# The first up-projection block on tokens not yet normalised

### Which function is being tuned?

```python
out, ... = mixer(h, ...)                                # ends in o @ w_out
x = x + g1 * out
h = rmsnorm(x, norm2_g) * (1 + sc2) + sh2
x = x + g2 * conv_ffn(h, w_up, conv_w, conv_b, w_down)

def rmsnorm(x, g):
    return x * lax.rsqrt(jnp.mean(x * x, axis=-1, keepdims=True) + EPS) * g

def conv_ffn(h, w_up, conv_w, conv_b, w_down):
    u = h @ w_up                                        # 1024 -> 5632
    up = jnp.pad(u, ((0, 0), (1, 1), (0, 0)))
    u = up[:, :-2] * conv_w[0] + up[:, 1:-1] * conv_w[1] + up[:, 2:] * conv_w[2] + conv_b
    gate, val = jnp.split(u, 2, axis=-1)
    return (jax.nn.silu(gate) * val) @ w_down
```

### Which lines change?

Block 0 of the up-projection reads `h0`, the new tokens times the gain but without the inverse norm and without the shift; the shift stands in two further columns beside the 148 tokens (150 = `W0`). The sums are taken after the third of its slices, into the other accumulator. When block 0 is read out, its 148 columns are multiplied by the inverse norm, and the extra column is added per channel, both masked at the edge column. The splits of the last three early weight pairs move in between. Blocks 1 to 10 still read `h2`.

```diff
+W0 = OWN + 2
...
-            for k in range(KT):
-                pe.wait_ge(squared, k + 1)
-                mm = pe.matmul(banks[0][:, 0, 0:OWN], keep["ones"][:, :], sq[:, k, :], start=(k == 0), stop=(k == KT - 1))
-            mm.then_inc(summed, 1)
-
-            for b in range(U):
+            def sums():
+                for k in range(KT):
+                    pe.wait_ge(squared, k + 1)
+                    if k == 0:
+                        pe.wait_ge(x1_done, KT)
+                    mm = pe.matmul(banks[1][:, 0, 0:OWN], keep["ones"][:, :], sq[:, k, :], start=(k == 0), stop=(k == KT - 1))
+                mm.then_inc(summed, 1)
+
+            def first_up():
+                pe.wait_ge(x1_done, HALF)
+                pe.wait_ge(h0_lo, 1)
+                for k in range(KT):
+                    i = UP_AT + k
+                    pe.wait_ge(h0_lo, k + 2)
+                    if whole(i):
+                        raw = w.wait_raw(pe, ("w", i))
+                        pe.wait_ge(h0_whole_set, WHOLE.index(k) + 2)
+                        for c in range(4):
+                            mm = pe.matmul(banks[0][:, c, 0:W0], raw[:, c * P:(c + 1) * P], h0_whole[:, WHOLE.index(k), :], start=False, stop=(k == KT - 1))
+                    else:
+                        w.wait_low(pe, i)
+                        for c in range(4):
+                            mm = pair(pe, banks[0][:, c, 0:2 * W0], w.parts(i, slice(c * P, c * P + P)), h0[:, k, :, :], k == 0, False)
+                    mm.then_inc(w.released, 1)
+                    if k == 2:
+                        sums()
+
+            first_up()
+            for b in range(1, U):
...
@@ ScalarE
+            def high_h0(k):
+                act.wait_ge(x1_done, k + 1)
+                act.activation(h0[:, k, 0, 0:OWN], x1[:, k, :], ACT.Identity, scale=gain[:, k:k + 1]).then_inc(h0_hi, 1)
+                if k in WHOLE:
+                    act.activation(h0_whole[:, WHOLE.index(k), 0:OWN], x1[:, k, :], ACT.Identity, scale=gain[:, k:k + 1]).then_inc(h0_whole_set, 1)
...
             w.late_act(act, EARLY[:6])
             for k in range(HALF):
+                high_h0(k)
                 square(k)
             act.preload_act_table_set(LOG_AND_EXP)
             for k in range(HALF, KT):
+                high_h0(k)
                 square(k)
+            w.late_act(act, EARLY[6:8])
             act.wait_ge(summed, 1)
...
-            w.late_act(act, EARLY[6:])
+                if k == 3:
+                    w.late_act(act, EARLY[8:])
...
@@ VectorE
+            def low_h0(k):
+                dve.wait_ge(x1_done, k + 1)
+                dve.wait_ge(h0_hi, k + 1)
+                dve.scalar_tensor_tensor(out=h0[:, k, 1, 0:OWN], in0=x1[:, k, :], scalar=gain[:, k:k + 1], in1=h0[:, k, 0, 0:OWN].bitcast(F32),
+                                         op0=ALU.mult, op1=ALU.subtract).then_inc(h0_lo, 1)
...
             gated(x1, range(4), banks[0], G1, x1_done, xo)
+            for k in range(HALF):
+                low_h0(k)
             w.late_low(dve, EARLY[4:6])
-            gated_by_columns(x1, banks[1], G1, x1_done, xo, x1_cols, OUT_AT + 2 * KT)
+            gated_by_columns(x1, banks[1], G1, x1_done, xo, x1_cols, OUT_AT + 2 * KT, low_h0)
             dve.wait_ge(x1_done, KT)
             dve.wait_ge(rstd_done, 1)
+            dve.tensor_tensor(rstd_inside[:, :], rstd[:, :], inside[:, :], ALU.mult)
...
                 if k:
                     low_h2(k - 1)
+                if k in (2, 4, 6):
+                    w.late_low(dve, [EARLY[5 + k // 2]])
             low_h2(KT - 1)
-            w.late_low(dve, EARLY[6:])
...
+                if b == 0:
+                    link.wait(dve.tensor_tensor(u_wide[:, :, :], banks[0][:, :, 0:W0], lows[0][:, :, :], ALU.add))
+                    every = rstd_inside[:, :].rearrange("p (a n) -> p a n", a=1).to_broadcast([P, 4, OWN])
+                    link.wait(dve.tensor_tensor(u[0], u[0], every, ALU.mult))
+                    for c in range(4):
+                        op = dve.scalar_tensor_tensor(out=u[0][:, c, :], in0=inside[:, :], scalar=u_wide[:, c, OWN:OWN + 1], in1=u[0][:, c, :],
+                                                      op0=ALU.mult, op1=ALU.add)
+                    op.then_inc(u_done, 1)
+                    return
```

More of the change, by code:

```diff
@@ L1626, in finish @@
         h2 = sb("fi_h2", [P, KT, 2, OWN], F32R)
-        lows = [sb(f"fi_lows{j}", [P, 4, OWN]) for j in range(2)]
-        u = [sb(f"fi_u{j}", [P, 4, OWN]) for j in range(2)]
+        lows = [sb(f"fi_lows{j}", [P, 4, W0]) for j in range(2)]
+        u_wide = sb("fi_u0", [P, 4, W0])
+        u = [u_wide[:, :, 0:OWN], sb("fi_u1", [P, 4, OWN])[:, :, :]]
         conv = [sb(f"fi_conv{j}", [P, 4, OWN]) for j in range(2)]
@@ L1632, in finish @@
         g = sb("fi_g", [P, FT, 2, OWN], F32R)
+        h0 = g[:, FT - 9:, :, :].rearrange("p f a n -> p (f a n)")[:, 0:KT * 2 * W0].rearrange("p (k a n) -> p k a n", k=KT, a=2)
+        h0_whole = sb("fi_h0_whole", [P, len(WHOLE), W0])
+        inside = sb("fi_inside", [P, OWN])
+        rstd_inside = sb("fi_rstd_inside", [P, OWN])
         banks = [ctx.enter_context(nc.psum_tensor(f"fi_acc{j}", [P, 4, BLK], F32)) for j in range(2)]
@@ L1640, in finish @@
         h2_hi = sem("fi_h2_hi")
+        h0_shift = sem("fi_h0_shift")
+        h0_hi = sem("fi_h0_hi")
+        h0_whole_set = sem("fi_h0_whole_set")
+        h0_lo = sem("fi_h0_lo")
         h2_lo = sem("fi_h2_lo")
@@ L1724, in _ @@
                     i = UP_AT + b * KT + k
-                    if b == 0:
+                    if b == 1:
                         pe.wait_ge(h2_lo, k + 1)
@@ L1755, in square @@
                 act.activation(sq[:, k, :], x1[:, k, :], ACT.Square).then_inc(squared, 1)
+            shifts = modc[:, SH2 * KT:(SH2 + 1) * KT].rearrange("p (k a) -> p k a", a=1)
+            def high_h0(k):
[3 more added lines that the diff above has]
+                    act.activation(h0_whole[:, WHOLE.index(k), 0:OWN], x1[:, k, :], ACT.Identity, scale=gain[:, k:k + 1]).then_inc(h0_whole_set, 1)
+            act.activation(h0[:, :, 0, OWN:W0], shifts.to_broadcast([P, KT, 2]), ACT.Copy).then_inc(h0_shift, 1)
+            act.activation(h0_whole[:, :, OWN:W0], shifts[:, WHOLE[0]:, :].to_broadcast([P, len(WHOLE), 2]), ACT.Copy).then_inc(h0_whole_set, 1)
             w.late_act(act, EARLY[:6])
             for k in range(HALF):
+                high_h0(k)
                 square(k)
@@ L1761, in _ @@
             for k in range(HALF, KT):
+                high_h0(k)
                 square(k)
+            w.late_act(act, EARLY[6:8])
             act.wait_ge(summed, 1)
-            link.wait(act.activation(rstd[:, :], banks[0][:, 0, 0:OWN], ACT.Ln, scale=1.0 / D, bias=keep["eps"][:, 0:1]))
+            link.wait(act.activation(rstd[:, :], banks[1][:, 0, 0:OWN], ACT.Ln, scale=1.0 / D, bias=keep["eps"][:, 0:1]))
             act.activation(rstd[:, :], rstd[:, :], ACT.Exp, scale=-0.5).then_inc(rstd_done, 1)
@@ L1778, in take_lows @@
                     act.wait_ge(u_done, b - 1)
-                act.activation(lows[b % 2][:, :, :], banks[b % 2][:, :, OWN:2 * OWN], ACT.Copy).then_inc(lows_read, 1)
+                n = OWN if b else W0
+                act.activation(lows[b % 2][:, :, 0:n], banks[b % 2][:, :, n:2 * n], ACT.Copy).then_inc(lows_read, 1)
             def centre(b):
@@ L1837, in _ @@
                                      op0=ALU.add, op1=ALU.mult)
+            link.wait(dve.memset(inside[:, :], 1.0))
+            edge_at = inside[:, CTX_AT - 1:CTX_AT]
+            dve.tensor_scalar(edge_at, edge_at, cols[:, COLS["edge"]], None, ALU.mult)
+            def low_h0(k):
[3 more added lines that the diff above has]
+                                         op0=ALU.mult, op1=ALU.subtract).then_inc(h0_lo, 1)
+            dve.wait_ge(h0_shift, 1)
+            shifts = modc[:, SH2 * KT:(SH2 + 1) * KT].rearrange("p (k a) -> p k a", a=1)
+            dve.tensor_tensor(h0[:, :, 1, OWN:W0], shifts.to_broadcast([P, KT, 2]), h0[:, :, 0, OWN:W0].bitcast(F32), ALU.subtract).then_inc(h0_lo, 1)
             dve.wait_ge(x_in, 16)
@@ L1872, in add_lows @@
                     dve.wait_ge(conv_done, 4 * (b - 1))
-                dve.tensor_tensor(u[b % 2][:, :, :], banks[b % 2][:, :, 0:OWN], lows[b % 2][:, :, :], ALU.add).then_inc(u_done, 1)
+                if b == 0:
[7 more added lines that the diff above has]
+                    return
+                dve.tensor_tensor(u[b % 2], banks[b % 2][:, :, 0:OWN], lows[b % 2][:, :, 0:OWN], ALU.add).then_inc(u_done, 1)
             def sides(b):
```

### Where does the old version spend its time?

The page is one execution under the profiler, slowest core; times in us unless marked ns, Lnnn a source line. Parts: engine busy times, 40 slices in busy tenths (PEclk is TensorE's granted clock), DMA queues, the critical chain, the costliest instruction groups (busy, mean ns, idle before and its releaser), DMA issues. The chain is left out here.

```text
span 490.4 us, 7401 instructions; the slowest of 8 cores (485.0 to 490.4 us)
## 1 busy us (share of the span) xinstructions
PE 456.5 (93%) x2741; PEld 382.8 (78%) x2741; DVE 359.2 (73%) x638; ACT 230.1 (47%) x387; POOL 66.2 (14%) x74
## 2 busy tenths in 40 slices
PE   0878999999999999999989989978799999999997
PEld 0314588887888998888868846758799999999997
DVE  1439798685898975667249985653887999999862
ACT  2536271434004764251032335545477768687740
POOL 0006142000000101121063102320000011110000
PEclk9987999999999999999999997999989999999999
DMA  8988838704465893336079234426947677678601
GB/s 227 323 272 264 254 126 245 251 0 173 128 216 171 266 332 132 94 116 221 0 179 188 100 122 132 145 53 210 313 168 290 231 288 268 249 267 267 239 1 51
DMA packets 26355, 92.85 MB, mean 189 GB/s; under 512 B 3012, under 2 KB 3908, under 8 KB 25808
## 3 DMA queue, kind: packets, MB, share of 16 engines
q1 hardware_dynamic: 25440, 90.41, 56.6%
q10 hardware_dynamic: 720, 1.45, 1.0%
q0 software_dynamic: 160, 0.52, 0.3%
HBM read 90.41 MB, written 1.96 MB: 188 GB/s over the span
## 5 line engine op out<-in xcount | busy, mean ns | idle before, releaser
L860 DVE SCALAR_TENSOR_TENSOR pj_mod_acc<-raw_slices,keep_csilu,pj_mod_acc 128x512 f32<-128x512 f32 x70 | 53.1, 759 | 12.7 <-DMA raw_slices<-in_stream 5.9
L313 PE MATMUL fi_acc<-fi_h,late_high_slices 128*128 128x296 f32 x192 | 51.4, 351 | 2.4 <-DVE fi_h L1858 2.4
L310 PE MATMUL fi_acc<-fi_h,late_low_slices 128*128 128x148 f32 x192 | 44.1, 237 | 0.0
L275 DVE TENSOR_TENSOR low_slices<-raw_slices,high_slices 128x512 fp32r<-128x512 f32 x53 | 35.1, 708 | 7.7 <-ACT high_slices L269 7.5
L313 PEld LDWEIGHTS fi_acc<-fi_h,late_high_slices 128*128 128x128 f32 x192 | 37.2, 194 | 2.7 <-DVE fi_h L1858 2.7
L269 ACT ACTIVATE high_slices<-raw_slices 128x512 fp32r<-128x512 f32 x58 | 34.6, 628 | 8.0 <-PE pj_unit L313 3.3
L310 PEld LDWEIGHTS fi_acc<-fi_h,late_low_slices 128*128 128x128 f32 x192 | 37.2, 196 | 0.0
L304 DVE TENSOR_TENSOR late_low_slices<-raw_slices,late_high_slices 128x1024 fp32r<-128x1024 f32 x25 | 30.1, 1220 | 7.9 <-ACT late_high_slices L297 7.5
L313 PE MATMUL fi_acc<-fi_g,late_high_slices 128*128 128x296 f32 x120 | 30.3, 341 | 0.0
L297 ACT ACTIVATE late_high_slices<-raw_slices 128x1024 fp32r<-128x1024 f32 x25 | 26.0, 1050 | 4.9 <-PE fi_acc L313 4.9
L310 PE MATMUL fi_acc<-fi_g,late_low_slices 128*128 128x148 f32 x120 | 27.6, 232 | 0.0
(11 more groups left out here) (311 smaller groups left out, 1256.1 us busy)
## 6 DMA issues: line engine op xcount, KB each, us to landing
raw_slices<-in_stream SPq DMA_DIRECT2D x116, 512.0 KB, 6.2
more_raw_slices<-in_stream SPq DMA_DIRECT2D x35, 512.0 KB, 6.6
tokens<-in_xT SPq DMA_DIRECT2D x4, 1024.0 KB, 12.8
mx_bias<-in_bias SPq DMA_DIRECT2D x8, 384.0 KB, 3.5
fi_x<-in_x_own SPq DMA_DIRECT2D x1, 592.0 KB, 5.7
mx_state<-in_start SPq DMA_DIRECT2D x1, 516.0 KB, 4.3
out_new_state<-mx_state SPq DMA_DIRECT2D x1, 516.0 KB
out_new_v<-values SPq DMA_DIRECT2D x1, 512.0 KB
```

What stands on the lines that cost most here:

```text
L275: return eng.tensor_tensor(lo, self.raw_at(PLACE["w", i]), hi.bitcast(F32), ALU.subtract)
L310: low = lambda: pe.matmul(out[:, 0:n], a[1], b[:, 0, :], start=False, stop=False)
L313: mm = pe.matmul(out, a[0], b, start=first, stop=last)
L860: dve.scalar_tensor_tensor(out=to, in0=raw, scalar=csilu[:, k:k + 1], in1=to, op0=ALU.mult, op1=ALU.add).then_inc(w.mod_used, 1)
```

### What were the times without the change?

| what | us |
|---|---|
| median of 3 runs (lowest, highest) | 494.83 (494.73, 496.05) |
| the profiled execution, time and span | 492.23, 490.4 |
| TensorE busy in the span | 456.5 (93%) |
| VectorE, ScalarE busy in the span | 359.2 (73%), 230.1 (47%) |
| TensorE, from the first to the end of the last matmul of the norm's sums (L1717) | 349.82 to 352.34 |
| one activation writing a 128x148 high part (L1769) | 0.42 |
| one VectorE subtraction making a 128x148 low part (L1851) | 0.37 |
| VectorE busy from 400 to 447 | 44.43 of 47.00 |
| granted TensorE clock, 356 to 358, 358 to 360, 360 to 362 | 0.66, 0.50, 0.99 |

### What was predicted before the run?

TensorE was taken to set the pace to the end, but fed by VectorE around the change. 494.8 plus 4.1 (block 2 late) plus 0.3 (clock drops) gave 499.2 us, range 495.5 to 502.2.

### Faster or slower?

Slower: a run takes 0.96% more time than it did.

The kernel with the change took 500.83 us (median of 5 runs, 499.51 to 501.35), the kernel before 496.05 us beside it (5 runs, 494.73 to 497.29). The ratio is 1.0096, 95% interval 1.0068 to 1.0123: slower, by 4.8 us between the medians, with 3.4 to 6.1 us in the interval. Medians here are over all runs of a kernel; ratios and intervals leave out the few runs in which the cores of one die took much longer at a lower clock, so a ratio can differ a little from that of two medians.

The account below looks back on a forecast made before the run.

Parts of the forecast that it names:

- TensorE loses its 2.43 us pause before block 0: TensorE's 2.43 us idle between the norm's sums and first up-projection goes; block 0 begins at about 349.7.
- The last new token slice comes 4.4 us later: Ahead of the sums, the last token slice is ready at 355.8, not 351.4; 1.5 us a slice against 0.7.
- TensorE waits 3.1 us at the moved sums: After three slices of block 0 (to 352.7), TensorE waits about 3.1 us at the sums.
- The sums run at full clock: Sums follow the slice ready at 355.8 and end at 358.0; block 0 ends near 363.2, if at full clock.
- clock drops cost 0.3 us net in all: TensorE's clock drops in the new gaps, net of the old one, cost 0.3 us.
- Two weight activations ahead of the logarithm delay it by 0.8 us: On ScalarE, two weight activations of 1.04 us precede the norm's logarithm, 0.8 us net.
- From the norm on, VectorE decides: After the sums, three 1.15 us weight pairs put the last normalised part near 370.6; block 0's combination takes 2.9, to 373.8.
- Block 2 is late by 4.1 us: Block 2's second weight pair is ready at 378.6, TensorE wanted it at 374.5: 4.1 us late.
- Afterwards nothing is added and nothing recovered: After block 2, VectorE has a little slack in each block (1.11 us), so nothing is added and the loss stays.

### Why was the prediction right?

The prediction was 499.2 us against 494.8 before, 4.4 us more, with 78% on slower. The medians showed 4.8 us more (500.83 and 496.05 us, ratio 1.0096, interval 1.0068 to 1.0123).

The main cause of the measured outcome: the change puts more work on VectorE, in two places one behind the other on the path to the weight pairs of block 2 of the up-projection, and TensorE, which starts block 0 without waiting for the norm, then waits for VectorE instead. The last stage, from its start to the readout of block 2, went from 45.86 to 49.82 us in the mean of the cores. The first place is the low part after each gated update, where VectorE stands 0.56 us for ScalarE four times: with those four low parts moved behind the updates, and nothing else changed, TensorE's pause ahead of the sums shrank or went, no core's sums ran at half clock, the stage took 47.22 us and the kernel 495.99 us (ratio to before 1.0019, 0.9981 to 1.0058). The second is the scaling of block 0's output: with the multiplication and the four shift additions left out, the stage took 47.74 us and the kernel 498.35 us (1.0060, 1.0029 to 1.0090). With both edits the stage took 45.24 us and the kernel 496.10 us (0.9993, 0.9963 to 1.0023), so the two add up: together they took off 4.58 us in the mean of the cores, where the loss was 3.96, and 3.59 us in the fastest core, where it was 3.77. The second of these runs leaves out work that the result needs, so it prices that work and is no way to save it.

Point by point.

- TensorE loses its 2.43 us pause before block 0 and starts it when the output projection ends. Right: after the change block 0 follows the projection directly. It bought nothing here. The waits on VectorE that replace it add up to 6.3 us in the slowest core (2.7 at the sums, 1.0 in block 1, 2.6 in block 2). Even with both costs taken away the stage was only 0.6 us shorter than before in the mean, and TensorE still waited 2.0 us for split weight pairs in the core read; whether the three weight pairs moved in between the normalised slices are the reason was not tested.
- The last new token slice comes 4.4 us later, because each slice takes 1.5 us instead of 0.7. The rate was nearly right (1.62 us). The delay was 3.6 us in the mean of the cores (17.43 to 20.98 us of the stage). The term was worked out on one core whose VectorE ran late already, where its own tokens had landed late (it waited 5.5 us for them); a core that waited 3.3 us had slack there, since the last column of the projection came later than VectorE.
- TensorE waits 3.1 us at the moved sums. In size this held for the slower cores only: 2.65 to 3.13 us in four cores, 1.18 to 1.56 in the other four.
- The sums run at full clock, and clock drops cost 0.3 us net in all. The first half missed in four cores: after their pause the granted clock was 0.50 to 0.72 of full, and the sums took 3.15 to 3.92 us instead of 2.25. With nine products of no use in the pause it stayed at 1.00 and they took 2.2 us everywhere. Counted from the last token slice, the drop delays block 2 by 0.5 to 1.4 us in half of the cores, about 0.5 us in the mean over all eight (their excess over 28.30 us is 1.35, 1.18, 0.55 and 1.19 us). But the kernel before has drops too: against 27.77 us in three of its cores at full clock (27.51 in the fourth), the four cores whose clock fell take 1.32 to 1.58 us more, about 0.7 us in the mean. The net is about zero, and the term of 0.3 us was small enough not to matter.
- Two weight activations ahead of the logarithm delay it by 0.8 us. Mis-sized: in the slowest core the logarithm waited 1.24 us for the sums after them, so they cost nothing; in a core with full clock the sums ended at 355.32 and the logarithm began at 355.70, at most 0.4 us.
- From the norm on, VectorE decides: with three weight pairs inside, the last normalised part comes 11.0 us after the inverse norm (7.3 + 0.2 + 3.5), and block 0's combination takes 2.9 us. Right: 364.09 to 375.03 is 10.9 us, and 375.05 to 377.91 is 2.86 us. One sum is off: the end at 370.6 plus 2.9 us is 373.5, not 373.8, so by its own terms block 2 would be 3.8 us late.
- Block 2 is late by 4.1 us, since its second weight pair comes last. Right in size (3.96 us in the mean). That its second pair decides was too narrow: with all three pairs split ahead of the side taps that wait of 1.2 us went, but 0.56 us came back in block 3, and the stage shortened by 0.64 us only (498.80 us, ratio 1.0080, 1.0047 to 1.0113).
- Afterwards nothing is added and nothing recovered. Right: from the readout of block 2 to the end the cores took 109.96 us before and 109.89 after.

The steps that missed pulled against each other. By the prediction's times the inverse norm comes 6.5 us later (the end of the sums at 358.0 instead of 352.34, and 0.8) and block 2 only 4.1 us later, so 2.4 us are won back in between. Measured, in the mean of the cores, the norm came 5.7 us later (19.28 to 25.02) and 1.8 us were won back (45.86 - 19.28 = 26.58 before, 49.82 - 25.02 = 24.80 after). Both were read too high from one core, whose tokens were late and whose block 0 ran in part at half clock: it took 27.4 us for that stretch, the cores at full clock 25.8. That the total of the stage came out at 4.0 us, where 4.1 + 0.3 was written, is so in part luck; that VectorE decides, and where, is not.

The expectation for the moved low parts missed as well: 3.6 us were expected and 2.6 came, since TensorE itself then reached the sums late. It was still in the three slices of block 0 that the change had put ahead of them (in one core sums from 18.94 us of the stage, the last token slice there at 17.34).

### What carries over to other kernels?

When a matrix product is freed from a norm by scaling its output later, price the engine that makes the operands and reads the outputs, not only the pause that goes: here 2.4 us of TensorE's pause stood against 2.1 us of scaling and 2.6 us of broken order on VectorE (with the clock loss that came of it). An operation that needs another engine's answer (here 0.56 us each time) belongs behind the independent work of its own engine, not between its pieces. And a stage is best compared from its own start and over all cores: one core's trace gave this one's terms up to a microsecond too high.

### What did the runs show of the hardware?

Whether a pause drops TensorE's clock differed from core to core. In the kernel before, the pause ahead of block 0 was 2.4 us in all eight cores; four fell to a granted clock of 0.50 behind it and four did not. Core 0 kept 1.00 in every stretch read from 345 to 385, core 2, after the same 2.43 us, was at 0.50 (1.2 GHz) between 358 and 360. In the kernel after, pauses of 1.18 to 1.56 us left the clock at full in all four cores, and with block 2's weight pairs ahead of the side taps one core paused 2.48 us and still ran its sums in 2.25 us, while with the scaling of block 0's output left out a core that paused 2.42 us took 3.80 us for them. The Trainium skill (TensorE: Matmul & The Clock Gate, Part 1: The HAM clock gate) says that a hardware monitor sets the clock "based on how busy the PE has been recently"; the run with the useless products agrees, as its clock stayed at 1.00 where the pause was filled.
